# A mixture-of-experts layer: the activation chain shared between ScalarE and VectorE, and four more weight tiles per group split in two

## The chip, the core and the metric

The kernel runs on one NeuronCore of a Trainium2 chip. The core has four engines that matter here, each with its own in-order queue of instructions: TensorE (PE, matrix products; its weight loads are shown as PEld), VectorE (DVE), ScalarE (ACT) and SyncE (SP, which issues the transfers of weights). They order their work among each other by semaphores alone. The metric is the device time of one execution in microseconds; the median of several runs counts.

## What is computed

One layer of a decoder: a mixer (three branches), a cross-attention, and a mixture of 16 experts in 4 groups. The change touches the experts alone. Their reference, in full (the first lines choose one group for each token and its two best experts, and their weights):

```python
def grouped_moe(h, router_w, router_b, w_gate, w_up, w_down):
    ...
    for e in range(N_EXPERTS):
        a = jax.nn.silu(h @ w_gate[e]) * (h @ w_up[e])
        out = out + gates[..., e:e + 1] * (a @ w_down[e])
    return out
```

There are 256 tokens of width 1024, and each expert has a hidden width of 512. All is fp32, and has to stay nearly as exact as fp32.

## The kernel before

Some tiles are left alone: PE multiplies them as plain fp32 from the raw block (lines 1857 and 1903), and `e_hi` and `e_lo` then work on 1536 or 1024 columns in place of 2048. The table `DIRECT` says for how many tiles this holds; it has one entry for each pair of blocks, and it counts for the first block of the pair. Raw blocks land in a ring of 8 slots, `w_hi` and `w_lo` have rings of 4. SP reuses a raw slot when both parts are made, and for a block with a plain tile when PE has used it too.

**A group.** The experts run in four groups of four, numbered q = 0 to 3; a hardware loop runs the first three, the last one stands behind it. A group has 24 blocks in twelve pairs: gate 0, up 0, gate 1, down 0, up 1, gate 2, down 1, up 2, gate 3, down 2, up 3, down 3. The block numbers 0 to 23 that the text uses follow this order: blocks 10 and 11 are gate 2, 12 and 13 down 1, 16 and 17 gate 3, 18 and 19 down 2. `expert_group` writes each engine's queue out by hand: PE multiplies pair after pair; ACT and DVE prepare blocks a few ahead, in an order that `split_steps` fixes, with the other steps put between them.

**The activation chain.** After the products for `gate` and `up` of an expert, ACT scales both out of PSUM into `gu` (lines 837 and 846), and PE turns them (`e_turn`, line 1454) into banks 2 and 3 of PSUM. Each turned bank holds 4 x 2 x 64 columns: the second 64 of each pair are to be added to the first. The chain that makes `a_st`, PE's input for `down`, is then:

- DVE adds the halves of gate (`reduce_sum`, line 1390) and then of up (line 1392), 512 columns to 256 each;
- ACT takes the Silu of the first sum (line 851);
- DVE multiplies (line 1397), copies the product into fp32r (line 1400) and subtracts to get the rest (line 1402), which releases PE.

The four chains of a group are called chain 0 to 3. In ACT's queue, chain j stands behind the preparation of one or two blocks; chain 0 also stands behind a load of the activation table, once in each turn of the loop. Behind chain 3 ACT has to move the eight gathered tiles of the next group (`gathered`, line 815), and DVE's queue has the reading of the next group's slot gates (`slot_gates`, lines 1356 to 1360) between its two sums and its product. Around the chains lie ACT's `y_hi` (line 825), DVE's `y_lo` (line 1373) and PE's scatter (line 1884), by which an expert's result goes back to its tokens.

Of the kernel before, what the change touches and what calls it, by code (L numbers as in the profile page):

```python
# [40 lines left out]
NE, NG, EPG, FF = 16, 4, 4, 512  # L41
SLOTS = 64
# [5 lines left out]
E_RING = 8  # L48

DIRECT = (0, 0, 0, 1, 1, 1, 2, 1, 1, 1, 1, 0)
TOEP = 384

# [43 lines left out]
def build_program(nc, d_in, out):  # L98
    fp32, f32r, i32 = mybir.dt.float32, mybir.dt.float32r, mybir.dt.int32
    ALU, ACT, AX = mybir.AluOpType, mybir.ActivationFunctionType, mybir.AxisListType  # L100
# [4 lines left out]
    with ctx:  # L105
# [13 lines left out]
        def sb(name, shape, dt=fp32):  # L119
            return at(name, region(4 * int(np.prod(shape[1:]))), shape, dt)  # L120
# [114 lines left out]
        e_act = sb("e_act", [P, 3, FF // P, SLOTS])  # L235
        a_st = sb("a_st", [P, FF // P, P], f32r)
# [9 lines left out]
        ps = ctx.enter_context(nc.psum_tensor("ps", [P, 8, 512], fp32))  # L246

        def sem(name):
            return ctx.enter_context(nc.semaphore(name))
# [5 lines left out]
        mm_done = sem("w_block_used")  # L255
# [19 lines left out]
            x_probs_turned x_probs_moved merged_ready x2T_moved router_logits_done router_max_taken  # L275
            router_exp_done chosen places_done rounds_ready h_full_done h_hi_done h_lo_done
            sel_ready sel_turned selT_moved gathered gathered_moved slot_gates_done gu_moved
            gu_turned gate_summed gate_silu_done a_ready y_hi_done y_lo_done scattered half_down ws_masked
            out_ready half_rsqrt_ready slot_gates_moved zeros_written x2_rows odd_moved""".split()
        s = {n: sem(n) for n in names}  # L280

# [37 lines left out]
        NB1 = len(blocks)  # L319
        GB = 6 * EPG  # L320
# [5 lines left out]
        ex_block = {k: 2 * n for n, k in enumerate(ex_order)}  # L326

        direct = {2 * m: tiles for m, tiles in enumerate(DIRECT) if tiles}

# [4 lines left out]
        def split_steps(m, more, ahead=0):  # L335

            return range(max(2 * m - 2 + ahead, 0) + RING, min(2 * m + ahead + RING, GB + RING if more else GB))
# [63 lines left out]
            return w_raw[:, k, :], w_in_slot[k], -(-(NB1 - k) // RING) + n // E_RING + 1  # L402

        expert_block = [(j, which, half) for j, which in ex_order for half in range(2)]

        block = ctx.enter_context(nc.Block())

        def f32(v):
            return v.bitcast(fp32)
# [84 lines left out]
        def _(act):  # L494
            A = nc.scalar.activation
# [260 lines left out]
            def e_hi(q, n):  # L756

                b, nt = NB1 + n, 4 - direct.get(n % GB, 0)
                raw, landed, nth = e_slot(n)
                act.wait_ge(landed, 16 * (GB // E_RING) * q + 16 * nth)  # L760
                act.wait_ge(mm_done, GB * q + (b - RING + 1))
                A(w_hi[:, b % RING, 0:nt * COLS], raw[:, 0:nt * COLS], ACT.Copy).then_inc(hi_done, 1)  # L762
# [48 lines left out]
            def gathered(q, tiles, step=1):  # L811

                for t in tiles:
                    act.wait_ge(s["gathered"], FREE + KD * q + (t + 1))
                    A(xg[:, t, :, :].rearrange("p e (w c) -> p w e c", w=2),
                      ps[:, t % 2, :].rearrange("p (w e c) -> p w e c", w=2, e=EPG), ACT.Copy).then_inc(s["gathered_moved"], step)

            def y_hi_part(q, m, j):

                act.wait_ge(s["half_down"], EPG * q + (j + 1))  # L820
                act.wait_ge(s["scattered"], FREE + 2 * (EPG * q + j))
                for half in range(2):
                    if half:
                        act.wait_ge(mm_done, GB * q + (NB1 + 2 * m + 2))
                    A(y_hi[:, half * COLS:(half + 1) * COLS], ps[:, 2 + half, :], ACT.Copy,
                      scale=w_slot[:, j:j + 1]).then_inc(s["y_hi_done"], 1)

            def expert_group(q, more):
                for m, (j, which) in enumerate(ex_order[:-1]):
                    early, late = list(split_steps(m, more, ahead=1)), []  # L830
                    if which == "up":
                        early, late = early[:1], early[1:]
                    for n in early:
                        e_hi(q, n)
                    if which == "gate":
                        act.wait_ge(mm_done, GB * q + (NB1 + 2 * m + 2))
                        A(gu[:, 0, :], ps[:, 0, :], ACT.Copy, scale=rs_slot[:, j:j + 1]).then_inc(s["gu_moved"], 1)
                        if j == 0:

                            for half in range(2):  # L840
                                act.wait_ge(s["sel_turned"], FREE + 2 * q + (half + 1))
                                A(selT[:, 2 * half:2 * half + 2, :], ps[:, 2 + half, :].rearrange("p (e t) -> p e t", e=2),
                                  ACT.Copy).then_inc(s["selT_moved"], 1)
                    elif which == "up":
                        act.wait_ge(mm_done, GB * q + (NB1 + 2 * m + 2))
                        A(gu[:, 1, :], ps[:, 1, :], ACT.Copy, scale=rs_slot[:, j:j + 1]).then_inc(s["gu_moved"], 1)
                        for n in late:
                            e_hi(q, n)

                        act.wait_ge(s["gate_summed"], EPG * q + (j + 1))  # L850
                        A(e_act[:, 1], e_act[:, 0], ACT.Silu).then_inc(s["gate_silu_done"], 1)
                    else:
                        y_hi_part(q, m, j)

                if more:
                    gathered(q + 1, range(KD))
                for n in split_steps(len(ex_order) - 1, more, ahead=1):
                    e_hi(q, n)
                y_hi_part(q, len(ex_order) - 1, EPG - 1)
                for n in split_steps(len(ex_order), more, ahead=1):  # L860
                    e_hi(q, n)
# [33 lines left out]
        def _(dve):  # L895
            V = nc.vector
# [479 lines left out]
            def expert_group(q, g, more):  # L1376
                dve.drain()
                dve.wait_ge(s["y_hi_done"], FREE + 2 * EPG * q)
                V.tensor_copy(w_slot[:], w_slot_next[:])
                for m, (j, which) in enumerate(ex_order[:-1]):  # L1380
                    early, late = list(split_steps(m, more)), []
                    if m == len(ex_order) - 2:
                        early, late = early[:1], early[1:]
                    for n in early:
                        e_lo(q, n)
                    if which == "up":

                        parts = lambda b: ps[:, b, :].rearrange("p (k w c) -> p k c w", w=2, c=SLOTS)
                        dve.wait_ge(s["gu_turned"], 2 * (EPG * q + j) + 1)
                        V.reduce_sum(e_act[:, 0], parts(2), AX.X).then_inc(s["gate_summed"], 1)  # L1390
                        dve.wait_ge(s["gu_turned"], 2 * (EPG * q + j) + 2)
                        V.reduce_sum(e_act[:, 2], parts(3), AX.X)
                        if more and j == EPG - 1:
                            slot_gates(q + 1)
                        dve.drain()  # L1395
                        dve.wait_ge(s["gate_silu_done"], EPG * q + (j + 1))
                        V.tensor_tensor(e_act[:, 1], e_act[:, 1], e_act[:, 2], ALU.mult)
                        dve.drain()
                        dve.wait_ge(mm_done, GB * q + (NB1 + (ex_block[j - 1, "down"] + 2 if j else 0)))
                        V.tensor_copy(a_st[:, :, 0:SLOTS], e_act[:, 1])  # L1400
                        dve.drain()
                        V.tensor_tensor(a_st[:, :, SLOTS:P], e_act[:, 1], f32(a_st[:, :, 0:SLOTS]),  # L1402
                                        ALU.subtract).then_inc(s["a_ready"], 1)
                        for n in late:
                            e_lo(q, n)
                    elif which == "down":
                        y_lo_part(q, j)
                        if more and j == 1:
                            select(q + 1, g + 1)
                before_y, after_y = list(split_steps(len(ex_order) - 1, more)), list(split_steps(len(ex_order), more))  # L1410
                for n in before_y + after_y[:1]:
                    e_lo(q, n)
                y_lo_part(q, EPG - 1)
                for n in after_y[1:]:
                    e_lo(q, n)
# [557 lines left out]
```

## Time and profile before

| | us |
|---|---|
| median of 3 runs | 685.05 (680.68 to 687.97) |
| the profiled execution | 679.54 |
| its span, first to last instruction | 677.7 |
| PE busy over the span | 646.5 (95%) |
| DVE busy | 500.4 (74%) |
| ACT busy | 435.5 (64%) |
| PE's weight loads busy | 511.0 (75%) |

The page divides the span in 40 slices; the experts fill the last 16 or so. There DVE and ACT are far busier than the mean, DVE at nine tenths and more in most slices, and the transfers run at 300 to 390 GB/s. A product on PE is shown with an end that is modelled, and successive ones overlap, so that a busy PE can still be waiting. The table is therefore only a beginning: what ends a wait in a stretch is read from the order of time in that stretch.

### The profile page before, as it was taken

The page shows a single profiled execution, that of the slowest core. Times are in us where ns is not written, and L with a number is a line of the kernel's source. Part 1 is how long each engine was busy: PE and PEld are TensorE (multiplying, and loading weights), DVE is VectorE, ACT ScalarE, POOL GpSimd, SP SyncE. Part 2 cuts the span into 40 slices and gives each one's busy share as a digit, 9 for nine tenths or more (in the row PEclk, how much of TensorE's full clock was granted, in tenths as well). Part 3 has the DMA queues.
Part 4 walks back from the last instruction along what each step waited for, and adds up shares of the span by engine and source line. Part 5 has one row for each costly group of instructions (what it writes and reads, how often), then busy time and mean ns, then how long its engine had stood idle before and what let it go on. Part 6 is the DMA issues. An engine that isn't in the chain of part 4 may idle for free.

```text
span 677.7 us, 8736 instructions
## 1 busy us (share of the span) xinstructions
PE 646.5 (95%) x3026; PEld 511.0 (75%) x3026; DVE 500.4 (74%) x568; ACT 435.5 (64%) x476; POOL 19.2 (3%) x13
## 2 busy tenths in 40 slices
PE   5999999999999999999989899999999999999996
PEld 4887888778777788888877777767677777687774
DVE  4543696753775539867655769998899889989996
ACT  6544637434945447354564758789877897788781
POOL 0100000400100000000000000000000000000000
PEclk9999999999999999999999789999999999999999
DMA  9945466643533255555049238999799979998961
GB/s 339 362 164 181 163 239 226 242 161 116 196 93 94 106 205 187 188 186 186 1 135 423 98 115 292 384 391 359 301 386 376 377 277 370 386 381 319 364 252 62
DMA packets 49053, 164.04 MB, mean 242 GB/s; under 512 B 4377, under 2 KB 9179, under 8 KB 36732
## 3 DMA queue, kind: packets, MB, share of 16 engines
q1 hardware_dynamic: 44432, 158.81, 63.3%
q10 hardware_dynamic: 4588, 4.80, 2.2%
q8 instruction: 19, 0.31, 0.2%
q14 instruction: 14, 0.11, 0.0%
HBM read 162.53 MB, written 2.64 MB: 244 GB/s over the span
## 4 chain that ended last, share of the span: by engine, by line
PE 71%; DVE 13%; issue 8%; ACT 5%; DVEq 2%; DMA 1%; SPq 0%; ACTq 0%
PE ps L1481 14%; PE ps L1473 14%; PE ps L1474 14%; PE ps L1854 8%; DVE w_lo L1229 6%; PE ps L1454 4%; PE ps L1899 3%; PE ps L1884 3%; PE ps L1836 2%; PE ps L1641 1%; DVEq L1395 1%; PE ps L1616 1%; DVE y_lo L1373 1%; ACT w_hi L762 1%; PE ps L1857 1%
## 5 line engine op out<-in xcount | busy, mean ns | idle before, releaser
L903 DVE TENSOR_TENSOR w_lo<-w_raw,w_hi 128x2048 fp32r<-128x2048 f32 (+2 forms) x54 | 118.5, 2211 | 56.2 <-ACT w_hi L501 55.6
L1473 PE MATMUL ps<-w_hi,act_hi 128*128 128x512 f32 (+1 forms) x304 | 118.6, 392 | 1.7 <-ACT w_hi L501 1.7
L501 ACT ACTIVATE w_hi<-w_raw 128x2048 fp32r<-128x2048 f32 (+2 forms) x54 | 99.1, 1855 | 27.4 <-PE ps L1481 26.1
L1474 PE MATMUL ps<-w_hi,act_lo 128*128 128x512 f32 (+1 forms) x304 | 116.3, 384 | 0.0
L1229 DVE TENSOR_TENSOR w_lo<-w_raw,w_hi 128x2048 fp32r<-128x2048 f32 (+1 forms) x48 | 99.4, 2108 | 6.8 <-ACT w_hi L762 6.0
L1229 DVE TENSOR_TENSOR w_lo<-e_raw,w_hi 128x2048 fp32r<-128x2048 f32 (+2 forms) x48 | 97.3, 2064 | 1.4 <-ACT w_hi L762 1.3
L762 ACT ACTIVATE w_hi<-w_raw 128x2048 fp32r<-128x2048 f32 (+1 forms) x48 | 83.8, 1765 | 0.2 <-issue 0.2
L762 ACT ACTIVATE w_hi<-e_raw 128x2048 fp32r<-128x2048 f32 (+2 forms) x48 | 82.2, 1728 | 1.1 <-PE ps L1854 1.0
L1854 PE MATMUL ps<-w_hi,xg 128*128 128x512 f32 x236 | 75.0, 436 | 1.0 <-DVE xg L1366 1.0
L1481 PE MATMUL ps<-w_lo,act_hi 128*128 128x512 f32 (+1 forms) x304 | 74.4, 387 | 0.0
L1473 PEld LDWEIGHTS ps<-w_hi,act_hi 128*128 128x128 f32 x304 | 57.1, 188 | 14.3 <-issue 3.3
L1854 PE MATMUL ps<-w_lo,xg 128*128 128x512 f32 x236 | 65.6, 396 | 0.0
L1474 PEld LDWEIGHTS ps<-w_hi,act_lo 128*128 128x128 f32 x304 | 57.1, 188 | 10.6
L1481 PEld LDWEIGHTS ps<-w_lo,act_hi 128*128 128x128 f32 x304 | 55.7, 188 | 11.6 <-issue 0.7
L1854 PEld LDWEIGHTS ps<-w_hi,xg 128*128 128x128 f32 x236 | 43.3, 189 | 18.1 <-issue 10.7
L1854 PEld LDWEIGHTS ps<-w_lo,xg 128*128 128x128 f32 x236 | 44.4, 188 | 10.9
L1899 PE MATMUL ps<-w_hi,a_st 128*128 128x512 f32 x112 | 39.3, 444 | 1.7 <-DVE a_st L1402 1.5
L1899 PE MATMUL ps<-w_lo,a_st 128*128 128x512 f32 x112 | 35.2, 407 | 3.8 <-DVE w_lo L1229 3.8
L1899 PEld LDWEIGHTS ps<-w_hi,a_st 128*128 128x128 f32 x112 | 20.3, 188 | 13.1 <-issue 10.0
L1899 PEld LDWEIGHTS ps<-w_lo,a_st 128*128 128x128 f32 x112 | 20.0, 188 | 12.5 <-DVE w_lo L1229 8.6
L880 POOL TENSOR_TENSOR stat<-stat,const 128x2 f32<-128x2 f32 (+2 forms) x9 | 19.0, 2108 | 356.9 <-DVE stat L930 178.1
L1884 PE MATMUL ps<-y_hi,selT 128*128 128x512 f32 x64 | 26.0, 406 | 1.3 <-DVE y_lo L1373 1.3
(316 smaller groups left out, 959.8 us busy)
## 6 DMA issues: line engine op xcount, KB each, us to landing
w_raw<-in_w_in SPq DMA_DIRECT2D x32, 1024.0 KB, 5.4
w_raw<-in_w_expert_gate SPq DMA_DIRECT2D x24, 1024.0 KB, 7.1
e_raw<-in_w_expert_down SPq DMA_DIRECT2D x24, 1024.0 KB, 7.8
w_raw<-in_w_expert_up SPq DMA_DIRECT2D x16, 1024.0 KB, 8.3
e_raw<-in_w_expert_up SPq DMA_DIRECT2D x16, 1024.0 KB, 7.2
e_raw<-in_w_expert_gate SPq DMA_DIRECT2D x8, 1024.0 KB, 9.4
w_raw<-in_w_expert_down SPq DMA_DIRECT2D x8, 1024.0 KB, 7.0
w_raw<-in_w_xkv SPq DMA_DIRECT2D x4, 1024.0 KB, 5.8
```

The costliest lines, as they stand in the source:

```text
L501: A(bview(w_hi, b, blocks[b].shape), bview(w_raw, b, blocks[b].shape), ACT.Copy).then_inc(hi_done, 1)
L762: A(w_hi[:, b % RING, 0:nt * COLS], raw[:, 0:nt * COLS], ACT.Copy).then_inc(hi_done, 1)
L880: nc.gpsimd.tensor_tensor(dst, src, minus_half[:, 0:w], ALU.pow).then_inc(s_rs[n], 1)
L903: V.tensor_tensor(bview(w_lo, b, sh), bview(w_raw, b, sh), f32(bview(w_hi, b, sh)), ALU.subtract).then_inc(lo_done, 1)
L1229: V.tensor_tensor(w_lo[:, b % RING, 0:nt * COLS], e_slot(n)[0][:, 0:nt * COLS], f32(w_hi[:, b % RING, 0:nt * COLS]), ALU.subtract).then_in ...
L1454: return nc.tensor.transpose(dst, src, ident[0:n, 0:n])
L1473: MM(o, xh[:, t0 + k, i * P:(i + 1) * P], wh[:, k], start=first and k == 0, stop=False)
L1474: MM(o, xl[:, t0 + k, i * P:(i + 1) * P], wh[:, k], start=False, stop=False)
L1481: ins = MM(ps[:, banks + i, 0:width], xh[:, t0 + k, i * P:(i + 1) * P], wl[:, k], start=False, stop=last and k == nt - 1)
L1854: ins = MM(ps[:, bank, :], lhs[t], w[:, b % RING, t * COLS:(t + 1) * COLS], start=first and not k and t == 0, stop=last and k == 1 and t == 3)
L1884: ins = MM(ps[:, 4 + 2 * i + half, :], selT[:, j, i * P:(i + 1) * P], y[:, half * COLS:(half + 1) * COLS], start=False, stop=False, skip_g ...
L1899: ins = MM(ps[:, 2 + c % 2, :], a_st[:, 2 * part + c // 2, :], w[:, b % RING, c * COLS:(c + 1) * COLS], start=part == 0 and not k and c < ...
```

## The change

Two things are done together. The chain is written anew: ACT copies one half of each turned bank from PSUM into SBUF, DVE adds the other half to it, and the copy into fp32r goes from DVE to ACT. And `DIRECT` has five plain tiles per group in place of nine: blocks 10, 16 and 18 lose their only plain tile, block 12 one of two. These four tiles (sixteen in the program) are split from now on.

```diff
-DIRECT = (0, 0, 0, 1, 1, 1, 2, 1, 1, 1, 1, 0)
+DIRECT = (0, 0, 0, 1, 1, 0, 1, 1, 0, 0, 1, 0)
...
+        def kept(bank, part):
+            return ps[:, bank, :].rearrange("p (k w c) -> p k w c", w=2, c=SLOTS)[:, :, part]
...
-                        act.wait_ge(s["gate_summed"], EPG * q + (j + 1))
-                        A(e_act[:, 1], e_act[:, 0], ACT.Silu).then_inc(s["gate_silu_done"], 1)
+                        for k in range(2):
+                            act.wait_ge(s["gu_turned"], 2 * (EPG * q + j) + k + 1)
+                            A(e_act[:, 2 * k], kept(2 + k, 1), ACT.Copy).then_inc(s["chain_by_act"], 1)
+                        act.wait_ge(s["chain_by_dve"], 2 * (EPG * q + j) + 1)
+                        A(e_act[:, 1], e_act[:, 0], ACT.Silu).then_inc(s["chain_by_act"], 1)
+                        act.wait_ge(s["chain_by_dve"], 2 * (EPG * q + j) + 2)
+                        act.wait_ge(mm_done, GB * q + (NB1 + (ex_block[j - 1, "down"] + 2 if j else 0)))
+                        A(a_st[:, :, 0:SLOTS], e_act[:, 1], ACT.Copy).then_inc(s["chain_by_act"], 1)
...
-                        dve.wait_ge(s["gu_turned"], 2 * (EPG * q + j) + 1)
-                        V.reduce_sum(e_act[:, 0], parts(2), AX.X).then_inc(s["gate_summed"], 1)
-                        dve.wait_ge(s["gu_turned"], 2 * (EPG * q + j) + 2)
-                        V.reduce_sum(e_act[:, 2], parts(3), AX.X)
+                        n4 = 4 * (EPG * q + j)
+                        dve.wait_ge(s["chain_by_act"], n4 + 1)
+                        V.tensor_tensor(e_act[:, 0], e_act[:, 0], kept(2, 0), ALU.add).then_inc(s["chain_by_dve"], 1)
+                        dve.wait_ge(s["chain_by_act"], n4 + 2)
+                        V.tensor_tensor(e_act[:, 2], e_act[:, 2], kept(3, 0), ALU.add)
                         if more and j == EPG - 1:
                             slot_gates(q + 1)
                         dve.drain()
-                        dve.wait_ge(s["gate_silu_done"], EPG * q + (j + 1))
-                        V.tensor_tensor(e_act[:, 1], e_act[:, 1], e_act[:, 2], ALU.mult)
-                        dve.drain()
-                        dve.wait_ge(mm_done, GB * q + (NB1 + (ex_block[j - 1, "down"] + 2 if j else 0)))
-                        V.tensor_copy(a_st[:, :, 0:SLOTS], e_act[:, 1])
-                        dve.drain()
+                        dve.wait_ge(s["chain_by_act"], n4 + 3)
+                        V.tensor_tensor(e_act[:, 1], e_act[:, 1], e_act[:, 2], ALU.mult).then_inc(s["chain_by_dve"], 1)
+                        dve.wait_ge(s["chain_by_act"], n4 + 4)
                         V.tensor_tensor(a_st[:, :, SLOTS:P], e_act[:, 1], f32(a_st[:, :, 0:SLOTS]),
                                         ALU.subtract).then_inc(s["a_ready"], 1)
```

ACT's queue at chain 0, in the kernel before: the scaled copy of `up` out of PSUM, the preparation of block 6, the load of the table, the Silu, and block 7. (Rows of REGISTER_ALU and ISA only set up or hold a wait.)

```order
L846 ACTIVATE gu<-ps,rs_slot 128x512 [waits w_block_used]
L761 REGISTER_ALU [waits e_landed_6]
L762 ACTIVATE w_hi<-e_raw_141 128x1536 [waits w_block_used]
L850 ISA
L851 ACT_TABLE_LOAD
L851 ACTIVATE e_act<-e_act 128x256 [waits gate_summed]
L762 ACTIVATE w_hi<-e_raw_142 128x2048 [waits w_block_used,e_landed_7]
```

The same place in the changed kernel (its lines stand 4 to 10 further down).

```order
L850 ACTIVATE gu<-ps,rs_slot 128x512 [waits w_block_used]
L765 REGISTER_ALU [waits e_landed_6]
L766 ACTIVATE w_hi<-e_raw_141 128x1536 [waits w_block_used]
L855 ISA
L856 ACTIVATE e_act<-ps 128x256 [waits gu_turned]
L855 REGISTER_ALU
L856 ACTIVATE e_act<-ps 128x256 [waits gu_turned]
L858 ACT_TABLE_LOAD
L858 ACTIVATE e_act<-e_act 128x256 [waits chain_by_dve]
L860 REGISTER_ALU [waits chain_by_dve]
L861 ACTIVATE a_st<-e_act 128x4x64 [waits w_block_used]
L766 ACTIVATE w_hi<-e_raw_142 128x2048 [waits w_block_used,e_landed_7]
```

Two copies from PSUM now stand ahead of the table load, and block 7 stands behind a further copy that waits for DVE's product.

DVE's queue at chain 1, in the kernel before: block 11, the two sums, the product, the copy, the rest, and block 12.

```order
L1229 TENSOR_TENSOR w_lo<-w_raw,w_hi 128x2048 [waits w_hi_done]
L1389 ISA
L1390 TENSOR_REDUCE e_act<-ps 128x256 [waits gu_turned]
L1391 REGISTER_ALU
L1392 TENSOR_REDUCE e_act<-ps 128x256 [waits gu_turned]
L1396 REGISTER_ALU
L1397 TENSOR_TENSOR e_act<-e_act 128x256 [waits gate_silu_done]
L1400 CAST a_st<-e_act 128x4x64 [waits w_block_used]
L1402 TENSOR_TENSOR a_st<-e_act,a_st 128x4x64
L1228 REGISTER_ALU
L1229 TENSOR_TENSOR w_lo<-e_raw_55,w_hi 128x1024 [waits w_hi_done]
```

The same place in the changed kernel.

```order
L1239 TENSOR_TENSOR w_lo<-w_raw,w_hi 128x2048 [waits w_hi_done]
L1399 ISA
L1400 TENSOR_TENSOR e_act<-e_act,ps 128x256 [waits chain_by_act]
L1401 REGISTER_ALU
L1402 TENSOR_TENSOR e_act<-e_act,ps 128x256 [waits chain_by_act]
L1406 REGISTER_ALU
L1407 TENSOR_TENSOR e_act<-e_act 128x256 [waits chain_by_act]
L1408 REGISTER_ALU
L1409 TENSOR_TENSOR a_st<-e_act,a_st 128x4x64 [waits chain_by_act]
L1238 REGISTER_ALU
L1239 TENSOR_TENSOR w_lo<-e_raw_55,w_hi 128x1536 [waits w_hi_done]
```

DVE has one instruction less in the chain, all four that are left wait for ACT, and block 12 has a tile more.

ACT's queue at chain 3 of the kernel before goes from block 24 (block 0 of the next group) over the Silu to the first gathered tile.

```order
L762 ACTIVATE w_hi<-w_raw 128x2048 [waits w_block_used]
L850 REGISTER_ALU
L851 ACTIVATE e_act<-e_act 128x256 [waits gate_summed]
L814 ISA
L815 ACTIVATE xg<-ps 128x2x4x64 [waits gathered]
```

The same place in the changed kernel.

```order
L766 ACTIVATE w_hi<-w_raw 128x2048 [waits w_block_used]
L855 ISA
L856 ACTIVATE e_act<-ps 128x256 [waits gu_turned]
L855 REGISTER_ALU
L856 ACTIVATE e_act<-ps 128x256 [waits gu_turned]
L858 ACTIVATE e_act<-e_act 128x256 [waits chain_by_dve]
L861 ACTIVATE a_st<-e_act 128x4x64 [waits w_block_used,chain_by_dve]
L818 ISA
L819 ACTIVATE xg<-ps 128x2x4x64 [waits gathered]
```

The gathered tiles now stand behind a copy that waits for DVE's product, and DVE's product stands, as before, behind its reading of the slot gates.

## Rows read from the trace of the kernel before

**Rows 1.** Stretch of one turn: length, busy PE, PEld, DVE, ACT, POOL; clock, DMA, GB/s

```profile
482.32:552.96 70.64, 68.55 (x306) 51.51 (x305) 64.90 (x62) 59.10 (x57) 0.00 (x0) 1.00 0.92 357
```

**Rows 2.** Chain that ended last, in order of time: start us, us, what

```profile
482.32 1.09 issue
...
533.33 1.91 ACT w_hi L762
...
552.96 1.09 issue
```

**Rows 3.** Groups by line and shape, 400 to 680 us: busy us, mean ns

```profile
L1229 DVE TENSOR_TENSOR w_lo<-e_raw,w_hi 128x2048 fp32r<-128x2048 f32 x32 | 73.1, 2286 | 1.4 <-ACT w_hi L762 1.3
...
L762 ACT ACTIVATE w_hi<-e_raw 128x2048 fp32r<-128x2048 f32 x32 | 60.7, 1908 | 1.1 <-PE ps L1854 1.0
...
L1229 DVE TENSOR_TENSOR w_lo<-w_raw,w_hi 128x1536 fp32r<-128x1536 f32 x16 | 28.0, 1751 | 0.0
...
L762 ACT ACTIVATE w_hi<-w_raw 128x1536 fp32r<-128x1536 f32 x16 | 23.6, 1476 | 0.0
```

**Rows 4.** Chain that ended last, in the last group, where PE ends everything

```profile
644.26 0.86 PE ps L1857 x2
645.12 1.88 PE ps L1854 x8
```

**Rows 5.** DVE in order of time at chain 1: start us, us, what [idle before]

```profile
494.67 0.69 DVE L1390 TENSOR_REDUCE e_act<-ps 128x256 f32<-128x512 f32 x1
...
496.61 0.29 DVE L1400 CAST a_st<-e_act 128x256 fp32r<-128x256 f32 x1
496.98 0.42 DVE L1402 TENSOR_TENSOR a_st<-e_act,a_st 128x256 fp32r<-128x256 f32 x1
497.32 7.29 DVE L1229 TENSOR_TENSOR w_lo<-e_raw,w_hi 128x1024 fp32r<-128x1024 f32 x4
```

**Rows 6.** Groups by line and shape over the whole span: nearest kin of the new instructions

```profile
L1082 DVE SCALAR_TENSOR_TENSOR lg<-ps,toep 128x256 f32<-128x256 f32 x4 | 1.7, 417 | 3.7 <-PE ps L1616 3.7
```

**Rows 7.** The same view for ACT

```profile
L851 ACT ACTIVATE e_act<-e_act 128x256 f32<-128x256 f32 x16 | 6.6, 415 | 18.9 <-DVE e_act L1390 18.8
...
L541 ACT ACTIVATE pT<-ps 128x256 f32<-128x256 f32 x4 | 1.5, 385 | 3.9 <-PE ps L1454 3.9
```

**Rows 8.** ACT in order of time, from chain 2 to the next group's chain 0

```profile
512.11 1.90 ACT L762 ACTIVATE w_hi<-w_raw 128x2048 fp32r<-128x2048 f32 x1
513.91 1.47 ACT L762 ACTIVATE w_hi<-e_raw 128x1536 fp32r<-128x1536 f32 x1
...
523.57 0.69 ACT L846 ACTIVATE gu<-ps,rs_slot 128x512 f32<-128x512 f32 x1 [1.06 <-PE ps L1854]
...
525.96 0.41 ACT L851 ACTIVATE e_act<-e_act 128x256 f32<-128x256 f32 x1
527.76 0.60 ACT L815 ACTIVATE xg<-ps 128x512 fp32r<-128x512 f32 x1 [1.40 <-PE ps L1836]
...
549.35 1.28 ACT L851 ACT_TABLE_LOAD   x1
550.64 0.42 ACT L851 ACTIVATE e_act<-e_act 128x256 f32<-128x256 f32 x1
```

**Rows 9.** DVE in order of time, at chain 2, chain 3 and behind it

```profile
511.07 0.68 DVE L1390 TENSOR_REDUCE e_act<-ps 128x256 f32<-128x512 f32 x1
...
527.19 0.16 DVE L1356 COPY w_slot_next<-ps 128x4 f32<-128x4 f32 x1 [0.93 <-PE ps L1819]
...
527.89 0.43 DVE L1397 TENSOR_TENSOR e_act<-e_act 128x256 f32<-128x256 f32 x1 [0.17 <-issue]
...
535.27 4.49 DVE L1229 TENSOR_TENSOR w_lo<-w_raw,w_hi 128x2048 fp32r<-128x2048 f32 x2 [1.68 <-ACT w_hi L762]
```

**Rows 10.** PE in order of time: a wait at down 2, and one at the last chain

```profile
515.52 0.98 PE L1899 MATMUL ps<-w_lo,a_st 128*128 128x512 f32 x3 [0.63 <-DVE w_lo L1229]
...
666.50 1.20 PE L1899 MATMUL ps<-w_hi,a_st 128*128 128x512 f32 x4 [1.47 <-DVE a_st L1402]
```

More of the change, by code:

```diff
@@ L277, in build_program @@
             sel_ready sel_turned selT_moved gathered gathered_moved slot_gates_done gu_moved
-            gu_turned gate_summed gate_silu_done a_ready y_hi_done y_lo_done scattered half_down ws_masked
+            gu_turned chain_by_dve chain_by_act a_ready y_hi_done y_lo_done scattered half_down ws_masked
             out_ready half_rsqrt_ready slot_gates_moved zeros_written x2_rows odd_moved""".split()
@@ L1386, in expert_group @@
                     if which == "up":
-                        parts = lambda b: ps[:, b, :].rearrange("p (k w c) -> p k c w", w=2, c=SLOTS)
-                        dve.wait_ge(s["gu_turned"], 2 * (EPG * q + j) + 1)
-                        V.reduce_sum(e_act[:, 0], parts(2), AX.X).then_inc(s["gate_summed"], 1)
-                        dve.wait_ge(s["gu_turned"], 2 * (EPG * q + j) + 2)
-                        V.reduce_sum(e_act[:, 2], parts(3), AX.X)
+                        n4 = 4 * (EPG * q + j)
[3 more added lines that the diff above has]
+                        V.tensor_tensor(e_act[:, 2], e_act[:, 2], kept(3, 0), ALU.add)
                         if more and j == EPG - 1:
```

## The prediction

> **What bounds the kernel now.** I read the busy time by stretch first, then the chain that ended last in order of time, and then each engine's order of time along that chain. The busy time of one turn of the loop shows no free engine: in 70.64 us DVE is busy 64.90 (92%), ACT 59.10 (84%), PE 68.55 as shown and its weight loads 51.51 [rows 1]. The chain says which of them ends a wait. It closes on itself: the same piece stands at 482.32 and at 552.96, one turn of 70.64 us [rows 2]. From 482 to 515.5 it is DVE almost without a break (three pairs of blocks, chain 1, three pairs, chain 2, block 18), until at 515.52 PE goes on, having waited 0.63 us for DVE's block 18 [rows 10]. From there PE leads to the gathering, where ACT and PE take turns; at 533.33 ACT goes on to a block [rows 2], for which DVE has waited 1.68 us [rows 9]. Then DVE, PE's scatter and PE's `up 0` lead to ACT: it ends block 6, loads the table at 549.35 and takes the Silu at 550.64 [rows 8], and chain 0 hands back to DVE. So each engine has its own stretch, and what the change is worth must be read there. In the last group there is no gathering and no table load; PE runs through nearly to the last chain, where it waits 1.47 us [rows 10]. The transfers keep their engines at 0.92 [rows 1], and no wait on this chain ends with a landing; a longer turn asks less of them, not more.
>
> [...]
>
> **What a tile costs.** A block of 2048 columns takes DVE 2.286 us and one of 1536 1.751, so a tile more is 0.535; for ACT 1.908 - 1.476 = 0.432 [rows 3]. A plain tile takes PE 0.86; 8 products of two parts take 1.88, so a split tile takes 2 x 0.235 = 0.47, and PE gains 0.39 [rows 4]. Four tiles a group: DVE +2.14, ACT +1.73, PE -1.56.
>
> **What the chain costs.** No addition of this shape is in the trace, but its kin are: a two-operand instruction of DVE with one operand in PSUM and 256 columns takes 0.417 [rows 6], and ACT takes 0.385 for 256 columns from PSUM and 0.415 from SBUF [rows 7]. I use 0.42 for DVE, 0.385 and 0.42 for ACT. ACT's instructions overlap by 0.1 (the block at 512.11 lasts 1.90, the next starts at 513.91) [rows 8], DVE's small ones by 0.07 (496.98 + 0.42, next at 497.32) [rows 5]. A handover takes 0.03: ACT's block ends at 533.33 + 1.91 = 535.24 and DVE, waiting for it, starts at 535.27 [rows 2, 9]. At chain 1 DVE now takes from 494.67 to 497.32, 2.65 us, with the Silu hidden [rows 5]. Afterwards, if both copies are ready: addition, Silu, product, copy, each about 0.42, with four handovers, and 0.35 until DVE may go on: 0.42 + 0.03 + 0.42 + 0.03 + 0.43 + 0.03 + 0.42 + 0.03 + 0.35 = 2.16. **DVE gains 0.49** per chain; the second addition lies under the Silu. Four chains give 1.96, less than the tiles' 2.14. So even DVE is not relieved, and ACT has three instructions more per chain (about 1.2) and is held until the product is there.
>
> **Along the loop**, with delays against the present times:
>
> Chain 0. ACT is late here, not DVE. Two copies stand before the table load: 0.385 + 0.385 with two overlaps of 0.1, **+0.6**.
>
> DVE from there to chain 2: blocks 10, 12 and 16 have a tile more, 3 x 0.535 = 1.60; chain 1 gives back 0.49. Chain 2, now at 511.07 [rows 9], comes 0.6 + 1.60 - 0.49 = **1.7** later. The PE and ACT work for those blocks lies under DVE's.
>
> Chain 2 on ACT. Now the next block starts at 512.11 [rows 8], 1.04 after the chain's start. Afterwards ACT is free after addition, Silu, product and copy: 0.45 + 0.45 + 0.46 + 0.32 = 1.68. ACT is then 1.7 + 0.64 = **2.3** late. Queued behind are five blocks, `gate 3` and `y_hi`.
>
> To chain 3. ACT now waits 1.06 for PE before 523.57 [rows 8]. PE itself is about 1.6 late: block 18 reaches it 1.7 + 0.535 - 0.49 later, block 19 likewise, and PE gives back some 0.2 to 0.4. So `up 3` comes out at 525.2, and ACT (2.3 - 1.06 = 1.25 late by itself) is ready by then: **+1.6**.
>
> Chain 3. ACT's copies start at 525.96 + 1.6 - 0.1 = 527.5; the additions end at 528.65. DVE reads the slot gates when PE has them, 527.19 + 1.6 = 528.8, which takes 0.70 up to the product, as now (527.19 to 527.89) [rows 9]. The product at 529.5, ACT's copy at 529.95, and the first gathered tile at 530.3 in place of 527.76 [rows 8]: **+2.5**. PE has two gathered tiles ready by then, so the pair catches up about 0.2. The block at 533.33 starts **2.3** later, and all that follows up to the next chain 0 is unchanged work. A turn takes 70.64 + 2.3.
>
> The last group. Chain 0 without a table load: the two copies and the longer way cost 0.8; with 1.60 for three tiles, -0.98 for chains 1 and 2 and +0.53 for block 18, DVE is 1.95 late at chain 3, where it used to wait 0.1 to 0.2; that chain is shorter by 0.49 at most. PE, which waited 1.47 there, starts `down 3` about **1.2** later. PE's own gain of 1.56 is spent waiting at blocks 6, 12 and 18.
>
> **Sum:** 3 x 2.3 + 1.2 = +8.1 us on the profiled execution's 679.54, which is 5.5 below the median of the runs; on the median, 685.05 + 8.1 = 693.1. I say 693.0.
>
> Bounds. A copy from PSUM at least 0.295, as DVE's fp32r copy [rows 5], at most 0.60, as a gathered tile of 512 [rows 8]; an addition 0.295 to 0.687, as the present sum [rows 9]. Copies count at chains 0 and 3: between -0.35 and +0.85 a turn. Additions count once in three chains: between -0.4 and +0.8 a turn. Together +8.1 lies between +5 and +14 at the extremes; near the kin rows, +5 to +11.
>
> **Rivals.** One percent, 6.85 us, is about what a measurement of this kernel can tell from no change.
>
> No change. ACT's idle time swallows its work: it waits 18.8 us for DVE's sums over the four groups [rows 7], and with it the copies are hidden. For: the copies of chains 1 and 2 are hidden so. Against: at chains 0 and 3 it is ACT that is late. If those two delays vanish (chain 0's 0.6, chain 3's 0.9), a turn costs +0.6 to +0.8 and the whole +2 to +3: about 688.
>
> Faster. PE bounds through its plain tiles, and DVE keeps ahead. It decides where a chain costs DVE no more than 2.65 - 0.535 = 2.11, that is, 0.05 less than my sum; with additions at 0.295 it costs 2.03. Then PE takes back 1.56 a group, 6.3, and the waits of 0.63 before blocks 6 and 18 go in three turns, 3.8 at most. The time is 685.05 - 6.3 - 0 to 3.8 = 675 to 679. For it: PE's unbroken last group. Against: chain 0 and chain 3 hang on ACT whatever DVE does.
>
> Slower still. ACT falls behind also at `y_hi`, which DVE's `y_lo` needs: by my sums it keeps only 0.2 there in chains 0 and 1. If copies cost 0.60, DVE waits some 0.4 twice a turn and chain 0 and 3 cost 0.85 more: +1.6 a turn, 693 + 5 to 7 = 698 to 700.
>
> **How the numbers follow.** Forecast 0.46 (own range 689 to 697), no change 0.21, faster 0.22, slower still 0.11. Slower by over 1% is above 691.9: 0.29 of the forecast's 0.46 and the 0.11, 0.40. Faster by over 1% is below 678.2: most of the third case, 0.20. Within 1%: 0.17 of the forecast, 0.21 and 0.02, 0.40. The range from 676 to 701 leaves out the lowest part of the third case and the tail of the last.
>
> **What would show it.** Right: a turn of about 73 us; the copies before the table load at chain 0; the first gathered tile waiting for ACT's copy, 1 us after PE had it; DVE's weight blocks still without a break from chain 0 to chain 2. Wrong: DVE waiting in chains 1 and 2 for copies (then slower still), or PE's waits at blocks 6 and 18 gone and a turn under 70 us (then faster). An addition or copy far from 0.42 breaks the sum.

## The result, and the profile after

The changed kernel takes 692.84 us (median of four runs, 688.91 to 698.1), the kernel before, with a fourth run added to the three of the table, 682.87 (679.14 to 687.97). The medians are 10.0 us apart; the ratio of the runs, which the text goes by, is 1.0136, with a 95% interval from 1.0079 to 1.0193: about 9.3 us slower. The profiled execution took 694.17 us. That is 14.6 more than the profiled one of before, and not all of it is the change's, as shown below.

A turn of the loop, from one table load at chain 0 to the next, has grown from 70.64 us [rows 1] to 72.96. The stretch after (length; busy PE, PEld, DVE, ACT, POOL; granted clock, DMA share, GB/s):

```profile
486.63:559.59 72.96, 67.28 (x306) 51.20 (x305) 63.90 (x58) 64.38 (x69) 0.00 (x0) 1.00 0.89 344
```

Against [rows 1] PE has lost 1.27 us of work, DVE 1.00, and ACT has gained 5.28. PE and DVE, which led most of the old chain of waits, have less to do, and the turn is 2.32 us longer. ACT, now as busy as DVE, has taken places on the chain that ended last (start us, us, what):

```profile
486.07 0.54 ACT e_act L856 x2
486.63 1.28 ACT L858
487.93 0.43 ACT e_act L858
488.38 0.43 DVE e_act L1407
488.92 0.42 ACT a_st L861
...
526.82 1.67 PE ps L1906 x6
...
536.99 0.44 DVE e_act L1407
537.77 0.59 ACT xg L819
...
559.59 1.28 ACT L858
```

Here the copies stand before the table load, the copy into fp32r lies between DVE's product and everything behind it, and the first gathered tile at 537.77 follows chain 3 instead of PE. The new instructions, groups by line and shape from 400 us on (busy us, mean ns | idle before, releaser), beside their kin in [rows 6, 7]:

```profile
L856 ACT ACTIVATE e_act<-ps 128x256 f32<-128x256 f32 x32 | 11.4, 381 | 2.6 <-PE ps L1461 1.8
...
L1400 DVE TENSOR_TENSOR e_act<-e_act,ps 128x256 f32<-128x256 f32 x16 | 6.7, 418 | 8.9 <-ACT e_act L856 8.9
...
L861 ACT ACTIVATE a_st<-e_act 128x256 fp32r<-128x256 f32 x16 | 6.7, 417 | 10.2 <-DVE e_act L1407 10.2
```

ACT in order of time, at chain 0, behind chain 2, and at chain 3 (answers to [rows 8]):

```profile
485.97 0.65 ACT L856 ACTIVATE e_act<-ps 128x256 f32<-128x256 f32 x2
...
488.92 0.42 ACT L861 ACTIVATE a_st<-e_act 128x256 fp32r<-128x256 f32 x1 [0.57 <-DVE e_act L1407]
...
521.82 1.90 ACT L766 ACTIVATE w_hi<-w_raw 128x2048 fp32r<-128x2048 f32 x1
...
532.67 0.69 ACT L850 ACTIVATE gu<-ps,rs_slot 128x512 f32<-128x512 f32 x1 [0.45 <-PE ps L1861]
...
537.45 0.42 ACT L861 ACTIVATE a_st<-e_act 128x256 fp32r<-128x256 f32 x1 [1.11 <-DVE e_act L1407]
537.77 1.07 ACT L819 ACTIVATE xg<-ps 128x512 fp32r<-128x512 f32 x2
```

In [rows 8] the first gathered tile waited 1.40 us for PE; here it has no wait, because PE's products for it ended at 536.83, 0.9 us before the copy ahead of it let ACT go on. DVE at chains 1 and 2 (answers to [rows 5, 9]):

```profile
503.17 0.41 DVE L1400 TENSOR_TENSOR e_act<-e_act,ps 128x256 f32<-128x256 f32 x1
...
504.07 0.43 DVE L1407 TENSOR_TENSOR e_act<-e_act 128x256 f32<-128x256 f32 x1 [0.15 <-ACT e_act L858]
504.98 0.43 DVE L1409 TENSOR_TENSOR a_st<-e_act,a_st 128x256 fp32r<-128x256 f32 x1 [0.48 <-ACT a_st L861]
505.32 7.82 DVE L1239 TENSOR_TENSOR w_lo<-e_raw,w_hi 128x1536 fp32r<-128x1536 f32 x4
...
520.13 0.41 DVE L1400 TENSOR_TENSOR e_act<-e_act,ps 128x256 f32<-128x256 f32 x1
```

And PE, where [rows 10] had one wait of 0.63 before block 18 and one of 1.47 in the last group (a wait of 0.63 before block 6 stood in that trace too):

```profile
489.92 0.97 PE L1906 MATMUL ps<-w_hi,a_st 128*128 128x512 f32 x3 [0.68 <-DVE a_st L1409]
491.51 0.96 PE L1906 MATMUL ps<-w_lo,a_st 128*128 128x512 f32 x3 [0.63 <-DVE w_lo L1239]
...
522.50 1.19 PE L1906 MATMUL ps<-w_hi,a_st 128*128 128x512 f32 x4 [0.80 <-DVE a_st L1409]
524.62 1.19 PE L1906 MATMUL ps<-w_lo,a_st 128*128 128x512 f32 x4 [0.93 <-DVE w_lo L1239]
...
526.82 0.73 PE L1906 MATMUL ps<-w_lo,a_st 128*128 128x512 f32 x2 [0.55 <-DVE w_lo L1239]
...
681.22 1.19 PE L1906 MATMUL ps<-w_hi,a_st 128*128 128x512 f32 x4 [1.56 <-DVE a_st L1409]
```

At chain 2 and `down 2` alone PE waits 0.80 + 0.93 + 0.55 = 2.28 us a turn, 1.65 more than the 0.63 of before. The 1.56 that four split tiles save it [rows 4] are spent waiting for the engine that has to split them.

**Where the 14.6 us are.** Chain 0's first table load starts at 413.68 instead of 408.08, 5.60 later. The two copies in front explain 0.54 of that: from ACT's `gu` of `up 0` to the load it takes 2.62 us in place of 2.08, since the first copy overlaps the block before it. The other 5.06 arose ahead of that `gu`, where the code is the same. The first two turns are 2.31 and 2.32 longer, the third 2.52 up to ACT's first block behind the gathering (616.72), of which 0.74 arose in a stretch with a lower granted clock and 1.78 remain. From that block to `down 3` on PE it is 1.96 in the last group. The change's own share is so 0.54 + 2.31 + 2.32 + 1.78 + 1.96 = 8.9 us, close to the 9.3 of the ratio.

### The profile page after: what moved, and what is told of

It is laid out like the page before. It is cut to its first block, busy times and chain, and to the rows that moved or that the text cites. A ratio compares the mean times of both kernels' runs of the same rounds, so it can differ in the third digit from the quotient of the medians.

```text
span 692.4 us, 8812 instructions
## 1 busy us (share of the span) xinstructions
PE 649.8 (94%) x3026; PEld 516.0 (75%) x3026; DVE 496.4 (72%) x552; ACT 457.2 (66%) x524; POOL 19.1 (3%) x13
## 4 chain that ended last, share of the span: by engine, by line
PE 63%; DVE 18%; issue 8%; ACT 7%; DVEq 2%; DMA 1%; SPq 0%; ACTq 0%
PE ps L1480 14%; PE ps L1488 14%; PE ps L1481 13%; DVE w_lo L1239 12%; PE ps L1861 5%; PE ps L1461 4%; PE ps L1843 2%; PE ps L1891 2%; PE ps L1906 2%; ACT w_hi L766 2%; DVE y_lo L1383 2%; DVEq L1405 2%; PE ps L1648 1%; PE ps L1623 1%; DVE e_act L1407 1%
## 5 line engine op out<-in xcount | busy, mean ns | idle before, releaser
L1239 DVE TENSOR_TENSOR w_lo<-w_raw,w_hi 128x2048 fp32r<-128x2048 f32 (+1 forms) x48 | 105.8, 2241 | 8.4 <-ACT w_hi L766 7.7
L1239 DVE TENSOR_TENSOR w_lo<-e_raw,w_hi 128x2048 fp32r<-128x2048 f32 (+1 forms) x48 | 99.5, 2108 | 1.4 <-ACT w_hi L766 1.3
L766 ACT ACTIVATE w_hi<-w_raw 128x2048 fp32r<-128x2048 f32 (+1 forms) x48 | 88.9, 1871 | 0.2 <-issue 0.2
L766 ACT ACTIVATE w_hi<-e_raw 128x2048 fp32r<-128x2048 f32 (+1 forms) x48 | 83.9, 1763 | 1.2 <-PE ps L1861 1.2
L1861 PE MATMUL ps<-w_lo,xg 128*128 128x512 f32 x244 | 67.6, 397 | 0.0
L1861 PEld LDWEIGHTS ps<-w_hi,xg 128*128 128x128 f32 x244 | 44.8, 189 | 15.5 <-issue 6.9
L1861 PEld LDWEIGHTS ps<-w_lo,xg 128*128 128x128 f32 x244 | 45.9, 188 | 11.1
L1906 PE MATMUL ps<-w_lo,a_st 128*128 128x512 f32 x120 | 39.4, 427 | 8.9 <-DVE w_lo L1239 8.9
L1906 PEld LDWEIGHTS ps<-w_lo,a_st 128*128 128x128 f32 x120 | 21.5, 194 | 21.6 <-DVE w_lo L1239 18.1
L1906 PEld LDWEIGHTS ps<-w_hi,a_st 128*128 128x128 f32 x120 | 22.3, 192 | 16.8 <-issue 10.9
```

Source lines behind the costliest of these rows:

```text
L1239: V.tensor_tensor(w_lo[:, b % RING, 0:nt * COLS], e_slot(n)[0][:, 0:nt * COLS], f32(w_hi[:, b % RING, 0:nt * COLS]), ALU.subtract).then_in ...
L1861: ins = MM(ps[:, bank, :], lhs[t], w[:, b % RING, t * COLS:(t + 1) * COLS], start=first and not k and t == 0, stop=last and k == 1 and t == 3)
L1906: ins = MM(ps[:, 2 + c % 2, :], a_st[:, 2 * part + c // 2, :], w[:, b % RING, c * COLS:(c + 1) * COLS], start=part == 0 and not k and c < ...
```

## The experiments

The turn is cut in three at events that each kernel has: from the table load of chain 0 to ACT's `gu` of `up 3`, from there to the first gathered tile, and from there to the next table load. Where the load has moved, only the turn is given. It is the second turn of the loop; read at another of its events it differs by up to 0.02 us. Each ratio is against runs of the kernel before from the same series.

| kernel | load to `up 3` | to gathered | to load | turn | ratio of times, 95% |
|---|---|---|---|---|---|
| before | 44.85 | 4.19 | 21.59 | 70.64 | 1 |
| changed | 46.04 | 5.10 | 21.82 | 72.96 | 1.0136 (1.0079 to 1.0193) |
| chain_alone | 44.24 | 5.11 | 21.82 | 71.17 | 1.0036 (1.0004 to 1.0068) |
| tiles_alone | 46.98 | 4.19 | 21.59 | 72.76 | 1.0129 (1.0082 to 1.0176) |
| cast_on_dve | 45.90 | 4.19 | 22.14 | 72.24 | 1.0118 (1.0071 to 1.0164) |
| early_load | | | | 69.86 | 0.9963 (0.9935 to 0.9991) |
| changed_early_load | | | | 71.84 | 1.0092 (1.0060 to 1.0124) |
| cast_on_dve_early_load | | | | 69.01 | 0.9946 (0.9915 to 0.9977) |
| one_tile_moved | | | | 68.75 | 0.9922 (0.9891 to 0.9953) |
| block_behind_silu | | | | 68.49 | 0.9911 (0.9874 to 0.9949) |

### The chain alone

The changed kernel with the old table put back:

```diff
-DIRECT = (0, 0, 0, 1, 1, 0, 1, 1, 0, 0, 1, 0)
+DIRECT = (0, 0, 0, 1, 1, 1, 2, 1, 1, 1, 1, 0)
```

> The new chain with the old table of plain tiles (nine per group). Theory: the tiles are the larger part of the loss, since DVE leads from chain 0 to chain 2. Then the chain alone moves a turn (70.64 us) by +0.59 at chain 0, -0.49 at chain 1, and chain 3 holds the gathered tiles back by 0.9, of which PE's earlier up 3 takes 0.3 and the catching up 0.3: a turn of 70.9 to 71.0 and +1 to +2 us in all. Rival: what costs is that ACT is held, and the tiles are covered by the chain's gain; then a turn of about 73 us here, as in the changed kernel, and about +8 us.

Measured: 686.77 against 684.85 us and a turn of 71.17 us, some 0.2 above what was expected. The three pieces say why the chain doesn't pay even without the tiles. DVE's shorter chains give 0.61 up to `up 3`; chain 3 takes back 0.92, and the last piece 0.23 (the copies ahead of the table load cost 0.54, and the gathering catches up 0.31). ACT of this kernel at chain 3:

```profile
602.17 0.42 ACT L858 ACTIVATE e_act<-e_act 128x256 f32<-128x256 f32 x1 [0.21 <-DVE e_act L1400]
603.70 0.42 ACT L861 ACTIVATE a_st<-e_act 128x256 fp32r<-128x256 f32 x1 [1.11 <-DVE e_act L1407]
604.02 1.07 ACT L819 ACTIVATE xg<-ps 128x512 fp32r<-128x512 f32 x2
```

ACT stands 1.11 us idle for the product, with eight gathered tiles queued behind the copy. From the other side, PE's waits from chain 0 to the gathering:

```profile
557.96 0.96 PE L1906 MATMUL ps<-w_hi,a_st 128*128 128x512 f32 x3 [0.68 <-DVE a_st L1409]
559.55 0.96 PE L1906 MATMUL ps<-w_lo,a_st 128*128 128x512 f32 x3 [0.63 <-DVE w_lo L1239]
604.65 0.51 PE L1843 MATMUL ps<-sel,h_hi 128*128 128x256 f32 x2 [0.79 <-ACT xg L819]
```

The wait before block 18 is gone: with nine plain tiles PE runs from block 6 to the gathering without a stop. So only 0.61 of DVE's gain counts here; the rest ends on PE.

### The tiles alone

The kernel before with the new table:

```diff
-DIRECT = (0, 0, 0, 1, 1, 1, 2, 1, 1, 1, 1, 0)
+DIRECT = (0, 0, 0, 1, 1, 0, 1, 1, 0, 0, 1, 0)
```

> The old chain with the new table (five plain tiles per group). Theory: DVE is 1.60 later at chain 2 and 2.13 at block 18, PE gives back about 0.25, and up 3 and with it the gathered tiles come 1.9 later: a turn of 72.5 us and +7 to +8 us in all. Rival: ACT being held is what costs; then a turn of 70.6 us and no change, or less by PE's 1.56 per group.

Measured: 692.85 us against 684.85 and a turn of 72.76, again 0.2 to 0.3 above. Nearly the whole of the change's loss is here. The 2.13 us all lie before `up 3`; the other two pieces are as before to 0.01. Four tiles by 0.535 us of DVE [rows 3] are 2.14, so the tiles cost DVE's full price, and PE's 1.56 [rows 4] is worth nothing. PE in this kernel at `down 2`:

```profile
596.16 1.20 PE L1899 MATMUL ps<-w_hi,a_st 128*128 128x512 f32 x4 [1.30 <-DVE a_st L1402]
598.29 1.20 PE L1899 MATMUL ps<-w_lo,a_st 128*128 128x512 f32 x4 [0.93 <-DVE w_lo L1229]
600.49 0.73 PE L1899 MATMUL ps<-w_lo,a_st 128*128 128x512 f32 x2 [0.53 <-DVE w_lo L1229]
```

The two parts are not independent. Their turns alone are +0.53 and +2.12, together 2.65, and the change costs 2.32. With the split tiles DVE leads throughout, and the chain gives 2.13 - 1.19 = 0.94 up to `up 3`, two chains by nearly 0.49, in place of 0.61.

### The copy into fp32r back on DVE

The changed kernel, with ACT's two copies from PSUM kept, but the copy into `a_st` on DVE as before:

```diff
-                        act.wait_ge(s["chain_by_dve"], 2 * (EPG * q + j) + 2)
-                        act.wait_ge(mm_done, GB * q + (NB1 + (ex_block[j - 1, "down"] + 2 if j else 0)))
-                        A(a_st[:, :, 0:SLOTS], e_act[:, 1], ACT.Copy).then_inc(s["chain_by_act"], 1)
...
+                        V.tensor_copy(a_st[:, :, 0:SLOTS], e_act[:, 1])
+                        dve.drain()
```

> The changed kernel with the copy into fp32r put back on DVE; ACT keeps the two copies from PSUM and the Silu. Theory: moving that copy gave DVE 0.05 per chain at most the other way round (0.29 on DVE against 0.42 and two handovers), and holds ACT 0.9 longer per chain; ACT is free 0.77 after chain 2 begins in place of 1.68, the gathered tiles come 0.9 earlier, and a turn is 72.2 to 72.3 us in place of 72.96, about -2 us against the changed kernel in all. Rival: DVE's queue alone decides; then a turn stays at 72.9 or grows by the instruction that DVE has more (0.3 per chain, 74).

Measured: 691.61 us and a turn of 72.24, 0.72 less than the changed kernel and as expected. The interval of its ratio overlaps with the changed kernel's, so the turn decides here. ACT at chain 3:

```profile
535.78 0.42 ACT L858 ACTIVATE e_act<-e_act 128x256 f32<-128x256 f32 x1 [0.21 <-DVE e_act L1397]
536.73 0.60 ACT L819 ACTIVATE xg<-ps 128x512 fp32r<-128x512 f32 x1 [0.53 <-PE ps L1843]
```

The first gathered tile waits for PE again, and the piece before it is 4.19 as in the kernel before. So the 0.91 at chain 3 come from holding ACT for the product, and not from the two copies out of PSUM. The piece behind the gathering is 22.14, 0.55 longer than before: there the copies ahead of the table load show uncovered.

### The table load out of chain 0

The trace of before has two table loads in a turn, one at chain 0's Silu and one at the first copy behind the loop's start. One Silu of a single column, into a tile that nothing reads, at the top of the loop's body:

```diff
                 with act.Fori(0, NG - 1) as g:
+                    A(warm[:, 0:1], gains[:, 0:1], ACT.Silu)
                     expert_group(r * NG + g, True)
```

> The kernel before, with one Silu of a single column at the top of the loop's body, so that the table of the Silu is loaded there and not in chain 0. Theory: chain 0 ends a wait there, and the load lies on its path: the Silu starts at the first sum's end, the product 0.84 earlier, a turn of 69.8 us and -2.5 us in all (three turns). Rival: ACT's lateness at chain 0 is covered by something else, a turn of 70.6 us and no change.

> The changed kernel with the Silu's table loaded at the top of the loop's body. Theory: at chain 0 of the changed kernel the two copies and then the table load end the wait; without the load the Silu follows the first addition, the product comes 1.1 earlier, and a turn is 71.8 to 71.9 us in place of 72.96. Rival: at chain 0 DVE's weight blocks decide, and a turn stays at 72.9.

Measured: on the kernel before 682.29 us and a turn of 69.86, on the changed one 690.28 and 71.84, both as expected. ACT of the first, at the loop's start and at chain 0:

```profile
541.72 1.28 ACT L873 ACT_TABLE_LOAD   x1
543.01 0.20 ACT L873 ACTIVATE warm<-gains 128x1 f32<-128x1 f32 x1
...
551.34 0.42 ACT L852 ACTIVATE e_act<-e_act 128x256 f32<-128x256 f32 x1 [0.30 <-DVE e_act L1392]
551.66 1.90 ACT L763 ACTIVATE w_hi<-e_raw 128x2048 fp32r<-128x2048 f32 x1
```

The load at 549.35 in [rows 8] is gone, and the Silu waits for DVE's sum instead. It saves 0.78 us a turn in the kernel before and 1.12 in the changed one. The difference is who comes next: in the kernel before DVE's two sums are on the path as soon as the load is off it, in the changed one the chain goes through ACT's copies, and nearly all of the load's 1.28 counts. DVE's first addition at chain 0 of the changed kernel with the early Silu waits for ACT's copy:

```profile
556.10 0.42 DVE L1402 TENSOR_TENSOR e_act<-e_act,ps 128x256 f32<-128x256 f32 x1 [0.65 <-ACT e_act L857]
```

The load was a price at the place where ACT leads, and the change put two more copies at this place.

### What pays: the copies without the rest

The three findings together: the old table, ACT's two copies kept, the copy into fp32r on DVE, and the early Silu.

> Old table of plain tiles, table load at the top of the loop, ACT's two copies and the Silu on ACT, the copy into fp32r on DVE. Theory: against the kernel with the early load alone (a turn of 69.86) chain 0 loses 0.25 by the copies, chains 1 and 2 give DVE 0.54 each, and PE's wait of 0.64 at block 18 is all that this can take away: a turn of 69.2 to 69.4 us and -4 us in all against the kernel before. Rival: PE already leads there, and a turn stays at 69.8.

Measured: 680.54 us, a turn of 69.01, 0.85 below the early load alone. The chain's division pays where ACT isn't held (it wasn't run without the early Silu). The gain is 0.2 more than expected, and more than the 0.64 that PE's wait at block 18 was taken to allow: the wait that a row shows is counted from the modelled end of the product before. By their starts, the second group of products of `down 2` stands 1.57 us behind the first with the early load alone, and 0.70 here. PE's only wait before a `down` block in the turn is now the one of block 6:

```profile
558.78 0.96 PE L1908 MATMUL ps<-w_lo,a_st 128*128 128x512 f32 x3 [0.43 <-DVE w_lo L1238]
```

So PE leads from there to the gathering. This is the condition under which a plain tile could be worth moving, and one was moved: block 20's, whose splitting DVE does behind chain 2.

```diff
-DIRECT = (0, 0, 0, 1, 1, 1, 2, 1, 1, 1, 1, 0)
+DIRECT = (0, 0, 0, 1, 1, 1, 2, 1, 1, 1, 0, 0)
```

> As the last one, with the plain tile of block 20 (up 3) split as well, so eight plain tiles per group. Theory: from block 18 to the gathered tiles PE leads and DVE has slack (it waits 0.93 for the slot gates), so this one tile gives PE's 0.39 to every turn: 68.9 to 69.0 us, and 0.39 in the last group, -5.5 to -6 us in all. Rival: each split tile costs DVE's 0.53 wherever it stands, as the four of the change did: a turn of 69.8.

Measured: a turn of 68.75, a gain of 0.26 (0.20 in the third turn) where PE's price of 0.39 was expected. PE now takes 3.96 us for both blocks of `up 3` (third turn) in place of 4.13. The missing part shows at the second of them, block 21:

```profile
591.54 1.21 PE L1863 MATMUL ps<-w_lo,xg 128*128 128x512 f32 x4
```

DVE splits blocks 20 and 21 without a break until 587.00 + 4.49 = 591.49, and PE starts on block 21's `w_lo` at 591.54. The two groups of four products on either side of that start take 1.04 and 1.05 us in place of 0.94. So DVE is the next in line, with ACT close by: its `gu` of `up 3` waits 0.16 us for PE, against 0.78 with the tile plain. In the times the step (680.54 to 678.73) is within the intervals.

Last, ACT's weight block that stood between `gu` and the copies moved behind the Silu, for chains 0 and 3:

```diff
-                        for n in late:
-                            e_hi(q, n)
+                        if j not in (0, EPG - 1):
+                            for n in late:
+                                e_hi(q, n)
...
                         A(e_act[:, 1], e_act[:, 0], ACT.Silu).then_inc(s["chain_by_act"], 1)
+                        if j in (0, EPG - 1):
+                            for n in late:
+                                e_hi(q, n)
```

> As the last one, with ACT's block 6 at chain 0 and block 24 at chain 3 behind the Silu in place of ahead of the copies. Theory: ACT is late at chain 0; the Silu then starts when DVE's first addition is there, block 6 is ready just as DVE asks for it, and DVE starts its blocks 0.4 earlier, of which PE can use some: a turn of 68.5 to 68.9 us, -6 to -7 us in all. Rival: PE leads throughout by now, and a turn stays as without it, 68.9 to 69.0.

Measured: 677.93 us, a turn of 68.49. ACT at chain 0:

```profile
548.59 0.38 ACT L857 ACTIVATE e_act<-ps 128x256 f32<-128x256 f32 x1
549.54 0.38 ACT L857 ACTIVATE e_act<-ps 128x256 f32<-128x256 f32 x1 [0.57 <-PE ps L1466]
550.09 0.42 ACT L859 ACTIVATE e_act<-e_act 128x256 f32<-128x256 f32 x1 [0.17 <-DVE e_act L1402]
550.42 3.28 ACT L767 ACTIVATE w_hi<-e_raw 128x1536 fp32r<-128x1536 f32 x2
```

Now the copies wait for PE's turned bank, the Silu 0.17 for DVE, and no row shows PE waiting for a split block in the turn. At chain 3 the same move takes some of the gain back, since block 24 now stands between the Silu and the first gathered tile, and PE waits for ACT there:

```profile
597.95 0.51 PE L1848 MATMUL ps<-sel,h_hi 128*128 128x256 f32 x2 [0.39 <-ACT xg L820]
```

In the second turn it is 4.70 us from `up 3`'s `gu` to the first gathered tile in place of one_tile_moved's 4.18, and the rest of the turn up to `up 0`'s `gu` gives back 0.31; from `up 0`'s `gu` to `up 3`'s it is 0.46 less. So the move pays at chain 0 and costs 0.21 at chain 3; chain 0 alone wasn't run. As a time the step is within the intervals again. The kernel with all of these beats both: 0.9911 of the time before (0.9874 to 0.9949), some 6 us, where the change loses 9.

## Why the prediction was right, and which term was off

The forecast was 693.0 us, the measured median is 692.84. That they agree to 0.2 us is in part luck: the forecast started from 685.05, and with the fourth run the kernel before has a median 2.2 us lower. By the difference, the forecast's +8.1 stands against +9.3 on the ratio and 8.9 in the stretches. Step by step, in the second turn (486.63 to 559.59):

- **The new instructions.** 0.385, 0.42 and 0.42 were taken from the kin rows; 0.381, 0.418 and 0.417 were measured. The bounds from -0.4 to +0.85 a turn around them were not needed.
- **Chain 0: +0.6.** From `up 0`'s `gu` to DVE's first weight block it is 484.01 to 489.71, 5.70; before it was 5.11, so +0.59. The copies stand before the load, as said.
- **DVE to chain 2: +1.60 - 0.49.** From 489.71 to 520.13 it is 30.42, before 29.32: +1.10. Chain 1 takes DVE 2.15, 503.17 to 505.32; 2.16 was worked out.
- **ACT behind chain 2: 1.68.** Chain start 520.13 to the next block 521.82, 1.69.
- **`up 3`: +1.6.** From `up 0`'s `gu` it is 1.73 later (0.59 + 1.10 + 0.04), and ACT's wait there shrank from 1.06 to 0.45, where 1.6 - 1.25 = 0.35 follows from the forecast. PE gave back nothing of its forecast 0.2 to 0.4: it waits at `down 2` for `a_st` (0.80) and for both blocks (0.93 and 0.55).
- **Chain 3: +0.9, then a little back.** `up 3` to the first gathered tile takes 5.10 in place of 4.19, +0.91; the gathering gives back 0.31 against a forecast 0.2. cast_on_dve shows that this term belongs to the copy on ACT.
- **The turn: +2.3.** Measured +2.32.
- **The last group: +1.2** is the term that was mis-sized; it measured +1.96. DVE comes to its last block before chain 3 2.07 late, counted from ACT's first block behind the gathering (676.09 - 616.72 = 59.37, before 661.26 - 603.96 = 57.30), near the forecast's 1.95. But the prediction let DVE's old wait of 0.1 to 0.2 there absorb some of it, and it grew instead: ACT's copies wait 0.72 us for PE's turned bank and DVE's addition 0.31 for the copies (0.10 before). And chain 3 up to PE is shorter by 0.33 (681.22 - 678.69 = 2.53, before 666.50 - 663.64 = 2.86), not 0.49. With DVE's start of chain 3 0.22 later behind its block, 2.07 + 0.22 - 0.33 = 1.96. The copies wait because PE ends `up 3` 1.87 late (chain 0 0.93, DVE from there to chain 2 1.10, and only 0.16 given back), since PE's relief was waited away before, and its turning feeds ACT's copies.

DVE and ACT in the last group's chain 3 (answers to the 1.47 us in [rows 10]): DVE in the kernel before, then ACT and DVE in the changed one:

```profile
663.64 0.69 DVE L1390 TENSOR_REDUCE e_act<-ps 128x256 f32<-128x512 f32 x1
```

```profile
678.27 0.87 ACT L856 ACTIVATE e_act<-ps 128x256 f32<-128x256 f32 x2 [0.72 <-PE ps L1461]
```

```profile
678.69 0.42 DVE L1400 TENSOR_TENSOR e_act<-e_act,ps 128x256 f32<-128x256 f32 x1 [0.31 <-ACT e_act L856]
```

**The rivals.** No change fell with its two delays, which came as forecast, 0.59 and 0.91. Faster had its border at a chain of 2.11 us on DVE; it took 2.15, and the four tiles went on the path at DVE's price. The mechanism behind that rival is real all the same: in chain_alone PE does lead, and in one_tile_moved relief of PE pays, by 0.2 to 0.26 us for a tile, once the chains no longer cost ACT what they give DVE. Slower still would have needed copies of 0.60; and `y_lo` waits for ACT's `y_hi` 1.9 us over the four groups, as before (1.8).

DVE with 92% of the turn was ahead of PE's weight loads with 73% [rows 1], and work moved from PE to DVE cost DVE's full price (2.13 us a turn in tiles_alone). The Trainium skill (Perfetto Trace Analysis, section Identifying the Most-Contended Engine) takes the engine with the highest occupancy as the most contended, and judges TensorE by the share of its weight loads (and by its FLOPs) in place of its matmul busy time. By the weight loads, the trace and tiles_alone agree.

## What to carry to other kernels

Where several engines take turns at leading, the price of an instruction is that of the stretch in which it stands: the same four tiles were worth 1.56 us to PE in theory, nothing in fact, and cost 2.13 of DVE's 2.14. Moving links of a serial chain to a less busy engine helps only where that engine isn't itself being waited for; look for what is queued behind the moved instruction, since an engine that stands idle for 1.1 us ahead of a copy of 0.42 delays all of it. And test the two halves of a double change apart: here one part of the chain's new division gains, once the table load is out of its way, and the rest of the change buried it.

## What the runs showed of the hardware

**The activation table is loaded twice in each turn of a loop.** In the kernel before a load of 1.28 us stands at the first copy behind the loop's start (540.02) and another at the turn's first Silu (549.35), though copies behind the Silu run without a new load. One Silu at the top of the body leaves one load. The load's 1283 ns agree with the Trainium skill (ScalarE activation tables: per-element evaluation and per-set limits, section What a function is on this engine).

**A lower granted clock lengthened the profiled execution by more than 4 us outside the change.** Two stretches ahead of the experts, where the code is the same, first of the changed kernel (columns as in [rows 1]):

```profile
340.00:360.00 20.00, 17.41 (x83) 13.92 (x82) 9.66 (x21) 11.40 (x27) 1.64 (x1) 0.88 0.52 184
...
380.00:400.00 20.00, 18.30 (x89) 17.39 (x89) 10.88 (x44) 11.74 (x9) 0.00 (x0) 0.59 0.00 1
```

And of the kernel before:

```profile
340.00:360.00 20.00, 16.97 (x90) 13.93 (x89) 9.93 (x21) 11.89 (x28) 1.64 (x1) 1.00 0.56 204
...
380.00:400.00 20.00, 17.14 (x84) 15.14 (x84) 12.72 (x38) 10.90 (x10) 0.00 (x0) 0.71 0.00 1
```

Each of these stretches was granted 0.12 less. What that cost is read at DVE's events: it is 0.93 us later than in the kernel before at 355.62, 3.33 later at 364.50 (the 5 us from 355 were granted 0.53 in place of 1.00), and 4.94 later at 382.86 (the 5 us from 380: 0.50 in place of 0.84). So 4.0 of the 5.06 us that the experts start later arose where less was granted. The 0.93 is older: PE's first products with a weight, from 10.83 on, took 0.63 us in place of 0.40, although the granted clock reads 1.00 there in both; why, the runs don't show. A granted clock of 0.59 lies between the two levels, 1.2 and 2.4 GHz, and the 5 us from 380 and from 390 read 0.50, so the engine spent most of that stretch at the lower one. In the third turn four products at 597.57 took 2.04 us in place of 1.19 at the same place one turn before (the 5 us from 595 were granted 0.76); PE had waited 0.80 and 0.94 there, as it had 0.80 and 0.93 in the turn where nothing fell. Ahead of the fall at 355, too, it had waited 1.76 us for DVE, and 1.75 in the kernel before, where the clock stayed. Why the clock fell in the one and not in the other the runs don't show. For a comparison at one percent it means that a difference of two profiled executions is read by stretches at equal clock.
